# A hybrid decoder layer on eight cores: the first transfers in a row, and the attention totals of three head pairs on VectorE

## The edit

The first transfers are put in a row: SyncE issues x1 only when x0 has landed, GpSimd issues the K weights only when V's have landed and the Q weights when K's have; B, C and X weights follow one block earlier than before. In the context blocks the third V tile is moved behind the statistics of the next block. PSUM banks of the scores are chosen apart from those that the last convolution still reads. The small table `xtab` (20 KB, for the four extra rows of a head pair) is exponentiated before batch 8 instead of before batch 0. `finish` moves from GpSimd to VectorE, into batches 6 to 9 of the next head pair, between the table products. A few SBUF offsets rise by 64 bytes.

```diff
         if kind == "c":
-            return [("sq", j + 1)] + vs + [("st", j + 1), ("ln", j + 1), ("h", j + 1)] + ks
+            return [("sq", j + 1)] + vs[0:2] + [("st", j + 1), ("ln", j + 1), ("h", j + 1)] + vs[2:] + ks
...
+    S_BANK = [b for b in range(8) if b // 2 not in {bank_no[NB - 1, what, 3] // 2 for what in "BCX"}][0:4]
+    O_BANK = [b for b in range(8) if b not in S_BANK]
...
-                take(2 * (n % 2) + h)
+                take(S_BANK[2 * (n % 2) + h])
...
-            b0 = 4 + 2 * (bt["grp"] % 2)
+            b0 = O_BANK[2 * (bt["grp"] % 2)]
...
-        act.wait_ge(d_xtab, 16)
-        a.activation(out=xtab, in_=xtab, func=AF.Exp).then_inc(s_T, 1)
...
-                b0 = 2 * (n % 2)
+                b0 = S_BANK[2 * (n % 2)]
+                if n == 8:
+                    act.wait_ge(d_xtab, 16)
+                    a.activation(out=xtab, in_=xtab, func=AF.Exp).then_inc(s_T, 1)
...
+        def finish(hp, k):
+
+            acc, done = acc3[hp % 2], s_attn3 if hp == 3 else s_attn
+            dve.wait_ge(s_ard, 4 * hp + k + 1)
+            if k == 0:
+                v.tensor_tensor(out=attnT3[:, hp, 0:2], in0=acc[:, 0, 0:2], in1=acc[:, 1, 0:2], op=ALU.mult)
+            num, rec = by_token(acc, k)
+            v.tensor_tensor(out=v3(attnT3[:, hp, 2 + 512 * k:514 + 512 * k], 128), in0=num, in1=rec, op=ALU.mult).then_inc(done, 1)
...
             for gr in due.get(n, []):
                 gather(gr)
+            for hp in range(3):
+                if 0 <= n - hp_end[hp] - 6 < 4:
+                    finish(hp, n - hp_end[hp] - 6)
...
         load_w(G_V)
+        pool.wait_ge(d_win[G_V], 16)
         load_w(G_K)
         h_of(0)
+        pool.wait_ge(d_win[G_K], 16)
+        load_w(G_Q)
...
-                    if k in (2, 3, 4, 5):
-                        load_w((G_Q, G_B, G_C, G_X)[k - 2])
+                    if k in (2, 3, 4):
+                        load_w((G_B, G_C, G_X)[k - 2])
...
-        def finish(hp):
-            acc = acc3[hp % 2]
-            for k in range(4):
-                pool.wait_ge(s_ard, 4 * hp + k + 1)
...
-                g.tensor_tensor(out=v3(attnT3[:, hp, 2 + 512 * k:514 + 512 * k], 128), in0=num, in1=rec, op=ALU.mult).then_inc(s_attn, 1)
...
         load_x(0)
         sy.dma_start(out=vecs, in_=vecs_d[:, :]).then_inc(d_vecs, 16)
+        sp.wait_ge(d_x[0], 16)
         load_x(1)
         load_x(2)
```

More of the change, by code:

```diff
@@ L103, in build_program @@
     hN = [sb(f"hN{i}", (160000, 167424)[i], 8 * MAXN, BF16) for i in range(2)]
[L104 to L110, removed]
+    vst = [sb(f"vst{i}", off, 512, BF16) for i, off in enumerate((166336, 173760, 174784, 199360, 200384, 201408, 202432, 203456))]
+    c_sb = sb("c_sb", 175872, MAXN)
+    ub = v3(sb("ub", 177472, 4 * 400), 4)
+    t1 = sb("t1", 183872, MAXN)
+    rstd1 = sb("rstd1", 185472, MAXN)
+    wm3 = [v3(sb(f"wm{i}", 187072 + 4096 * i, 8 * 256, BF16), 8) for i in range(2)]
+    memn = sb("memn", 195264, 8 * 256, BF16)
     memn3 = v3(memn, 8)
@@ L505, in qk @@
                         rows = slice(64 * h, 64 * h + 64)
-                        m = t.matmul(bank(2 * (n % 2) + h, u["n"], 256 * ui + u["col"]),
+                        m = t.matmul(bank(S_BANK[2 * (n % 2) + h], u["n"], 256 * ui + u["col"]),
                                      lhsT=kT3[rows, bt["hp"], cols(k0, u["d"], 128)],
@@ L510, in qk @@
             for h in range(2):
-                free[2 * (n % 2) + h] = (s_e, n + 1)
+                free[S_BANK[2 * (n % 2) + h]] = (s_e, n + 1)
         def out_cols(bt, o, u):
@@ L1046, in gather @@
             dve.wait_ge(s_av, batches.index(bt) + 1)
-            b0 = 4 + 2 * (gr % 2)
+            b0 = O_BANK[2 * (gr % 2)]
             src = v3(psall[:, b0 * 512:b0 * 512 + 1024], 2)
@@ L1085, in _ @@
                 gather(gr)
+            for hp in range(3):
+                if 0 <= n - hp_end[hp] - 6 < 4:
+                    finish(hp, n - hp_end[hp] - 6)
         for k in range(4):
[L1087 to L1091, removed]
+            finish(3, k)
         def onorm(j):
@@ L1270, in _ @@
         g.dma_start(out=xtab, in_=xtb).then_inc(d_xtab, 16)
-        def finish(hp):
-            acc = acc3[hp % 2]
-            for k in range(4):
-                pool.wait_ge(s_ard, 4 * hp + k + 1)
-                if k == 0:
-                    g.tensor_tensor(out=attnT3[:, hp, 0:2], in0=acc[:, 0, 0:2], in1=acc[:, 1, 0:2], op=ALU.mult)
-                num, rec = by_token(acc, k)
-                g.tensor_tensor(out=v3(attnT3[:, hp, 2 + 512 * k:514 + 512 * k], 128), in0=num, in1=rec, op=ALU.mult).then_inc(s_attn, 1)
-        for hp in range(3):
-            finish(hp)
         pool.wait_ge(s_attn, 12)
```

## The computation

```python
h = rms_norm(x, g_mix)
q, k, v, gate_b, gate_c, x_in = split(h @ w_in, 6)          # 512 columns each
for w, d in ((128, 1), (512, 4), (2048, 16)):               # 8 heads x 64, causal, stride d
    o_i, m_i, s_i = dilated_window_attention(q, k, v, rel_bias, w, d)
attn = sum(wt_i * o_i) / sum(wt_i)                          # wt_i = s_i * exp(m_i - max m)
conv = gate_b * causal_dwconv(gate_c * x_in, w_short_conv)
x = x + concat(rms_norm(attn), rms_norm(conv)) @ w_out
x = x + memory_cross_attention(rms_norm(x), mem)            # 4 heads, 256 memory tokens
x = x + conv_ffn(rms_norm(x))                               # 1024 -> 2 x 2816 -> 1024
return rms_norm(x, g_final)
```

## The kernel as it stood

| what | value |
|---|---|
| median of 3 runs (lowest to highest) | 1192.21 us (1189.64 to 1193.2) |
| the profiled execution: time, span of its slowest core | 1193.06 us, 1191.5 us (core 2) |
| spans of the eight cores | 1172.3 to 1191.5 us |
| busy: TensorE, VectorE, ScalarE, GpSimd | 90%, 58%, 47%, 19% of the span |
| chain that ended last: TensorE, ScalarE, VectorE, GpSimd, DMA | 57%, 14%, 9%, 5%, 5% |
| TensorE busy in 0 to 30 us / 30 to 60 / 60 to 100 / 100 to 150 | 1.87 / 23.84 / 35.70 / 41.11 us |
| TensorE, VectorE, ScalarE busy in 300 to 400 us (attention) | 81.87, 82.46, 81.97 us |

### One profiled run, no edit

How to read it: one execution, slowest core, us unless ns; L and a number is a source line. 1 busy time by engine, 2 the same in 40 slices (tenths; PEclk the granted TensorE clock), 3 DMA queues, 4 the chain that set the end, 5 groups by cost and what they waited for, 6 DMA issues and landing times.

```text
span 1191.5 us, 21414 instructions; the slowest of 8 cores (1172.3 to 1191.5 us)
## 1 busy us (share of the span) xinstructions
PE 1072.6 (90%) x7732; PEld 617.8 (52%) x7744; DVE 690.7 (58%) x1146; ACT 558.0 (47%) x843; POOL 227.6 (19%) x217
## 2 busy tenths in 40 slices
PE   0786999999788887989999999999999999799996
PEld 0443566668566653545555554444444444455553
DVE  1443434443688886664465777777777777312233
ACT  1433333333688876444565365555555555112111
POOL 1332221110032220000000023333333333200000
PEclk9998999999889977999999999999999999899999
DMA  8498742315400049702000003222222210901113
GB/s 169 129 196 182 192 85 55 61 28 138 164 3 2 2 82 212 202 1 54 1 1 1 1 1 54 36 36 36 37 36 36 37 31 9 176 17 58 57 57 113
DMA packets 52454, 83.10 MB, mean 70 GB/s; under 512 B 2176, under 2 KB 44288, under 8 KB 51968
## 3 DMA queue, kind: packets, MB, share of 16 engines
q0 software_dynamic: 22288, 35.68, 19.0%
q1 hardware_dynamic: 30064, 46.06, 12.5%
HBM read 104.82 MB, written 12.58 MB: 99 GB/s over the span
## 4 chain that ended last, share of the span: by engine, by line
PE 57%; ACT 14%; issue 10%; DVE 9%; POOL 5%; DMA 5%; ACTq 0%; DVEq 0%; POOLq 0%; SPq 0%
PE psall L424 38%; PE psall L700 13%; POOL act L1307 5%; PE psall L545 3%; ACT tv L946 3%; ACT tg L946 3%; DVE tv L1197 3%; PE psall L506 3%; DMA w_in<-w_in 2%; ACT e_sb L819 2%; DVE tg L1193 2%; ACT tg L934 2%; DMA xs<-xT 2%; DVE hN L982 1%; ACT acc L800 1%
## 5 line engine op out<-in xcount | busy, mean ns | idle before, releaser
L424 PE MATMUL psall<-hf,wup 128*128 128x412 bf16 (+1 forms) x1760 | 323.5, 336 | 12.4 <-DVE tg L1197 2.7
L424 PEld LDWEIGHTS psall<-hf,wup 128*128 128x128 bf16 x1760 | 164.2, 97 | 171.4 <-issue 49.0
L1307 POOL TENSOR_TENSOR act<-tg,tv 128x410 bf16<-128x410 f32 (+1 forms) x110 | 116.0, 1054 | 347.9 <-ACT tg L934 347.8
L424 PE MATMUL psall<-hN,w_in 128*128 128x384 bf16 (+3 forms) x1152 | 170.8, 309 | 2.4 <-DMA w_in<-w_in 2.4
L700 PE MATMUL psall<-act,wdn 128*128 128x410 bf16 (+1 forms) x880 | 160.6, 338 | 6.3 <-DVE tg L1197 6.3
L946 ACT ACTIVATE tg<-psall,vecs 128x410 f32<-128x410 f32 (+1 forms) x110 | 76.1, 692 | 151.0 <-POOL act L1307 144.7
L424 PEld LDWEIGHTS psall<-hN,w_in 128*128 128x128 bf16 x1152 | 112.9, 98 | 57.5 <-issue 3.2
L700 PEld LDWEIGHTS psall<-act,wdn 128*128 128x128 bf16 x880 | 86.0, 98 | 75.6 <-issue 8.3
L1193 DVE SCALAR_TENSOR_TENSOR tg<-psall,vecs,tg 128x410 f32<-128x410 f32 (+1 forms) x110 | 70.9, 645 | 79.7 <-ACT tg L946 79.7
L819 ACT ACTIVATE e_sb<-psall 128x1024 bf16<-128x1024 f32 x96 | 94.7, 1021 | 15.2 <-PE psall L506 13.9
L982 DVE SCALAR_TENSOR_TENSOR hN<-xs,vecs,rstd 128x384 bf16<-128x384 f32 (+2 forms) x72 | 51.2, 776 | 83.7 <-ACT rstd L719 83.7
(11 more groups left out here) (122 smaller groups left out, 1319.1 us busy)
## 6 DMA issues: line engine op xcount, KB each, us to landing
wup<-w_up POOLq DMA_DIRECT2D x22, 512.0 KB, 5.1
xs<-xT SPq DMA_DIRECT2D x7, 1536.0 KB, 11.7
yT<-xres SPq DMA_DIRECT2D x16, 410.0 KB, 3.3
w_in<-w_in POOLq DMA_DIRECT2D x6, 1024.0 KB, 17.0
wdn<-w_down POOLq DMA_DIRECT2D x8, 704.0 KB, 13.9
xres<-xT SPq DMA_DIRECT2D x3, 1640.0 KB, 45.6
xs<-xT SPq DMA_DIRECT2D x4, 1024.0 KB, 10.9
V<-vscr SPq DMA_DIRECT2D x2, 2048.0 KB, 12.3
```

The lines of the kernel that those rows point to most:

```text
L424: m = t.matmul(out, lhsT=lhsT, rhs=rhs, start=i == 0, stop=i == len(pairs) - 1)
L1307: g.tensor_tensor(out=act_of(j, q)[:, 0:n], in0=tg[i % 2][:, 0:n], in1=tv[i % 2][:, 0:n], op=ALU.mult).then_inc(s_ab, 1)
```

## Forecast, written ahead of the run

TensorE was taken to bound the kernel except in two stretches where it idles, at the start and at attention's start. Terms 14 + 5.5 + 0 = 19.5 us took 1192.2 to about 1173 us, range 1163 to 1182.

## Timing with the edit

Faster: a run takes 0.69% less time than it did.

The changed kernel takes 1183.3 us (median of 4 runs) against 1190.9 us before: ratio 0.9931, interval 0.9911 to 0.9951. It is faster by about 8 us, where 19.5 were forecast.

The account below looks back on a forecast made before the run.

Parts of the forecast that it names:

- The start: First transfers up to the first own block: with transfers in a row, TensorE starts that block some 14 us earlier (10 to 18).
- the landing of the V weights: At the start: V lands near 17, the first projection starts near 22 and block 1 near 33 instead of 45.20.
- its case of no gain: GpSimd's waits for V and K keep blocks late, VectorE loses 2 us on each of twelve totals: 1211 us; slower 0.05.
- The x tile of the first own block: Before the first own block: its transfer, issued at 85.49, is issued about 12 us earlier, but now meets the X weights.
- The small table: Start of attention: without the 20 KB wait the first table product follows VectorE's convolution, gaining 4.7 us, perhaps 5.5.
- The totals: Attention: four products per head pair move to VectorE, about 1 us each, offset by less slowdown: 0, within 3 us.

## Review

### Why the forecast had the direction right and the size wrong

The main cause of the gain is two waits for transfers made shorter or taken off the path: undoing the order of the first transfers alone brings the kernel from 1183.3 back to 1187.7 us, undoing the later small table alone brings it to 1188.0 us. The main cause of its being small is a start worth 5.0 us instead of 14, and what the same edit gave back: twelve totals on VectorE, without which the kernel takes 1177.7 us.

- The start, forecast at 14 us (10 to 18): this is the step that failed, and it failed by block 1, the second block of tokens. The forecast put the landing of the V weights near 17 us, the first product near 22, and block 1 near 33, some 12 us sooner than before. On the mean of the eight cores V landed at 20.5 us (18.2 to 23.7; 28.1 before), the first product began at 25.5 (28.2 before) and block 1 at 40.1 (42.9 before): 2.8 us sooner. Two terms of that sum were too small. V landed 3.5 us later than forecast, while the 5 us from there to the first product, for GpSimd's share of the normalization, came out as forecast. And from the first product to block 1 it took 14.6 us and not 11: block 1 has to wait for its normalization, of which VectorE's part ended at 38.5 us, and GpSimd's part, which begins only when the K weights have landed (32.6 us), at 38.9. The forecast had no term for the landing of K; it named GpSimd's waits only in its case of no gain.
- What GpSimd's waits cost: before, the first product had begun as V landed, so 7.6 us won on V came out as 2.8, because GpSimd first waits for V, issues K, and only then does its 3.1 us of the first normalization; the same happens with K at the second. With those two pieces of work moved ahead of the waits, the first product began at 22.4 us, as forecast, but block 1 still at 39.2: the normalization was done at 35.8, and now the K products of block 0 waited for their weights, which landed at 33.6, and ended at 39.2. The first own block then began at 93.4 and 94.0 us in two executions instead of 99.3, but the spans of the timed runs, averaged over the cores, fell by 2.7 us only (1175.6 to 1172.9).
- From block 1 to the first own block the change brought 2.2 us more, about what the forecast had (14 after 12). Its reason is not shown. The x tile of the first own block, which the forecast saw issued about 12 us earlier, was issued 3.5 us earlier (79.8 us on the mean, 83.3 before), since the blocks ahead of it were late. Beside the weights it took no longer from issue to landing (12.4 us, 14.1 before), but on a slow core the x tile of a context block was still 17.1 us on the chain. Sending the B, C and X weights later, and nothing else, brought that tile in sooner and slowed the own block's (16.0 us), with the first own block at 99.7 us. The row below is of the kernel before, the next of the changed one, the slowest core each (stretch, its length, busy times of TensorE, its weight loads, VectorE, ScalarE and GpSimd, granted clock, DMA share, GB/s):

```profile
60.00:100.00 40.00, 35.70 (x196) 19.14 (x198) 18.96 (x30) 12.92 (x17) 14.28 (x12) 1.00 1.03 205
```

```profile
60.00:100.00 40.00, 35.19 (x182) 18.41 (x184) 19.15 (x30) 13.93 (x17) 12.33 (x11) 0.91 0.97 220
```

  The DMA engines were full here before the change and still are. (The granted clock of 0.91 comes earlier rather than in addition: from 100 to 150 us it was 0.90 before and 0.97 after.)
- The small table, forecast at 5.5 us: the mechanism was right and the size near. The first table product of attention came 3.1 us sooner relative to the first own block on the mean of the cores (4.3 on the slowest), and with the table put first again alone that stretch grew by 6.2 us and the kernel lost 4.6 us. Why undoing it costs more than it had brought stays open.
- The totals (the products of numerator and reciprocal), forecast at 0 within 3 us: the exchange was sized about right in busy time (13.5 us of slowed table products against twelve totals, of 1.27 us and not of 1 us as forecast) and wrong in place. Before, three of the four slowed products of a head pair fell into the batches in which ScalarE makes reciprocals beside its exponentials (1.0 us for an exponential, 0.7 and 0.6 us for the two steps of a reciprocal, in each batch); ScalarE was on the chain, VectorE had 1.6 and 0.4 us of idle time before the first two, and only the fourth, of 2.27 us, reached the chain. After, the totals come in batches 6 to 9, where VectorE sets the pace with 0.7 us for the table product, 1.27 for the total and a gather in some. From the table product of batch 6 to that of batch 10 it took 8.6 us instead of 6.2 in each of these head pairs (mean of eight cores); part of that was won back in the batches around, and 3.3 us over the three head pairs stayed lost. With the totals on GpSimd again and all else as changed, the three steps took 99.4 instead of 102.0 us, the mean span was 3.3 us shorter and the kernel took 1177.7 us.
- The Trainium skill (SBUF — State Buffer, "Who interferes with whom") says that a VectorE instruction with two SBUF inputs contends with a GpSimd instruction that reads SBUF, and that one with at most one SBUF input, outside the 2-port perf modes, doesn't. The trace agrees: beside GpSimd's products (1.96 to 2.47 us) a table product takes 1.35 to 2.29 us instead of 0.69, while the gather's copy out of PSUM takes 1.21 to 1.23 us with or without them. The traces also show what the length depends on: each of the 96 slowed table products of the kernel before, on eight cores, ended 0.54 to 0.56 us after the end of the GpSimd product in which it had started, so it waited for the rest of that product and no longer.

What was not tried: the moved V tile or the new banks alone, K issued beside V with x1 still behind x0, a placement of the totals in VectorE's idle time of batches 3 to 6, and the two better kernels (totals on GpSimd, normalizations ahead of the waits) in one.

### What to carry to other kernels

An engine that both issues transfers and computes runs in one order: a wait put ahead of a transfer also holds back the arithmetic behind it, so place the arithmetic that is ready first. When a first transfer is put ahead of a second, price the second one's landing too: here the K weights held block 1 even when GpSimd's arithmetic had been moved ahead of its waits. And compare two places for the same work by what is on the chain in each, not by busy time: three of four products slowed two- to threefold stayed off the chain where ScalarE set the pace, and the shorter totals cost time where VectorE did. Where the cores' starts differ by their transfers, the slowest core's gain is not that of the mean, and a stage's start in one execution, even as a mean of eight cores, can be 2 us off.

### What was not expected of the hardware

Taking x1 and the K weights away from beside x0 did not bring x0 in sooner to speak of: its squares began at 10.4 to 16.6 us before (mean 13.5) and at 10.5 to 15.0 us after (mean 12.7). The cores still differ by 4 to 6 us in this first transfer, and it is not always the same core that is late.
